# The second mixer of a two-layer decoder step in halves: v's statistics between in_u's low parts, out_c behind the first half

**Profiler page.** The page is one execution under the profiler, slowest core; times in us unless marked ns, Lnnn a source line. Parts: engine busy times, 40 slices in busy tenths (PEclk is TensorE's granted clock), DMA queues, the critical chain, the costliest instruction groups (busy, mean ns, idle before and its releaser), DMA issues.

```text
span 440.2 us, 7309 instructions; the slowest of 8 cores (437.2 to 440.2 us)
## 1 busy us (share of the span) xinstructions
PE 366.5 (83%) x2321; PEld 269.0 (61%) x2321; DVE 297.4 (68%) x413; ACT 243.1 (55%) x300; POOL 36.9 (8%) x94
## 2 busy tenths in 40 slices
PE   1454999987766999989999997857958999999992
PEld 0132679855435778867776464644736878878781
DVE  1327678774526888787885546754777789899764
ACT  1104572673306697786783336415335897888842
POOL 8630007500000000000000000000000000000000
PEclk9985999999966999999999679968886999999996
DMA  7999999999999999999999999999999999999981
GB/s 226 328 339 331 346 345 339 350 299 322 340 339 342 341 345 342 346 337 336 319 351 337 351 343 342 343 341 334 341 332 333 348 339 339 342 342 337 336 280 49
DMA packets 20879, 143.86 MB, mean 327 GB/s; under 512 B 2481, under 2 KB 2737, under 8 KB 3817
## 3 DMA queue, kind: packets, MB, share of 16 engines
q1 hardware_dynamic: 20426, 142.75, 95.7%
q0 software_dynamic: 272, 0.38, 0.2%
q10 hardware_dynamic: 144, 0.26, 0.2%
HBM read 142.48 MB, written 0.90 MB: 326 GB/s over the span
## 4 chain that ended last, share of the span: by engine, by line
DMA 56%; PE 29%; DVE 7%; issue 3%; ACT 2%; SPq 1%; DVEq 0%; ACTq 0%
DMA raw<-in_stream 56%; PE psum L615 24%; DVE w_lo L1037 2%; PE psum L538 1%; SPq L387 1%; PE psum L788 1%; PE psum L513 1%; ACT w_hi L818 1%; PE psum L630 1%; PE psum L552 1%; DVE h_lo L1131 0%; PE psum L567 0%; DVE x L1147 0%; DVE h L1124 0%; DVE h L1247 0%
## 5 line engine op out<-in xcount | busy, mean ns | idle before, releaser
L1037 DVE TENSOR_TENSOR w_lo<-raw,w_hi 128x1024 fp32r<-128x1024 f32 x172 | 203.0, 1221 | 57.8 <-ACT w_hi L818 52.1
L818 ACT ACTIVATE w_hi<-raw 128x1024 fp32r<-128x1024 f32 x172 | 175.6, 1054 | 94.7 <-DMA raw<-in_stream 61.2
L615 PE MATMUL psum<-w_hi,h_hi 128*128 128x512 f32 x248 | 103.8, 418 | 31.3 <-DVE w_lo L1037 31.0
L615 PE MATMUL psum<-w_lo,h_hi 128*128 128x512 f32 x248 | 100.7, 406 | 0.0
L615 PE MATMUL psum<-w_hi,h_lo 128*128 128x512 f32 x248 | 100.3, 404 | 0.0
L615 PEld LDWEIGHTS psum<-w_hi,h_hi 128*128 128x128 f32 x248 | 49.2, 198 | 51.1 <-issue 41.2
L538 PE MATMUL psum<-raw,cT 128*32 128x256 f32 x720 | 53.0, 439 | 25.0 <-DMA raw<-in_stream 25.0
L615 PEld LDWEIGHTS psum<-w_hi,h_lo 128*128 128x128 f32 x248 | 48.9, 197 | 11.0
L615 PEld LDWEIGHTS psum<-w_lo,h_hi 128*128 128x128 f32 x248 | 49.2, 198 | 9.5
L538 PEld LDWEIGHTS psum<-raw,cT 128*32 128x32 f32 x720 | 23.7, 122 | 51.1 <-issue 42.1
L615 PE MATMUL psum<-w_hi,ft_hi 128*128 128x512 f32 x96 | 38.6, 402 | 3.4 <-DVE w_lo L1037 3.3
(11 more groups left out here) (138 smaller groups left out, 275.1 us busy)
## 6 DMA issues: line engine op xcount, KB each, us to landing
raw<-in_stream SPq DMA_DIRECT2D x133, 1024.0 KB, 9.3
raw<-in_stream SPq DMA_DIRECT2D x2, 512.0 KB, 8.4
x<-in_x SPq DMA_DIRECT2D x1, 512.0 KB, 7.6
ws_t<-in_ws_t SPq DMA_DIRECT2D x1, 512.0 KB, 26.3
w_pool<-in_w_pool SPq DMA_DIRECT2D x1, 256.0 KB, 23.6
out_y<-xn SPq DMA_DIRECT2D x1, 256.0 KB, 2.4
out_y<-xn ACTq DMA_DIRECT2D x1, 256.0 KB, 2.7
slot<-in_slot SPq DMA_DIRECT2D x1, 197.0 KB, 33.9
```

Source lines behind the costliest of these rows:

```text
L615: mm = nc.tensor.matmul(out[:, b, :], act[a][:, k0 + kk, :], w[c][:, piece * BANK:(piece + 1) * BANK], start=(first and kk == 0 and i == 0 ...
L818: sc.activation(w_hi[:, (2 * s + half) % HALVES, :], raw[:, n % RING, half * D:(half + 1) * D], ACT.Copy)\
L1037: dv.tensor_tensor(w_lo[:, buf, :], raw[:, n % RING, half * D:(half + 1) * D], w_hi[:, buf, :].bitcast(F32), ALU.subtract).then_inc(lo_rea ...
```

**Old kernel.**

- time, median of 3 runs: 442.38 us (440.28 to 444.77)
- profiled execution: 441.72 us, span of its slowest core 440.2 us (437.2 to 440.2)
- busy in the span: PE 366.5 us (83%), DVE 297.4 (68%), ACT 243.1 (55%), POOL 36.9 (8%)
- DMA: mean 327 GB/s; 99% to 100% busy in the stretches from 230 to 420 us
- chain that ended last: DMA 56%, PE 29%, DVE 7%, issue 3%, ACT 2%
- issue to landing of a block: 9.3 us; of the last block's halves 8.4 us
- granted TensorE clock: 0.72 in 292 to 307 us, 0.84 in 307 to 332, 0.85 in 332 to 352, 1.00 from 352 to 428

**Task.**

```python
def odd_mixer(h, w_in, g_v, b_v, w_s, b_s, w_out):      # layer 1; D_C = 1024, 8 heads of 128
    z = h @ w_in
    u, v = z[..., :D_C], z[..., D_C:]
    v = layernorm(v, g_v, b_v)                          # mean and variance over all 1024 columns
    ws = (w_s * tril)[:, :L, :L]
    s = einsum('hts,bnshd->bnthd', ws, vc) + b_s        # one 128x128 product a head
    y = u * s
    return y @ w_out, v

def trunk(...):
    for l in range(2):
        sh1, sc1, gt1, sh2, sc2, gt2 = adaln(c, w_ada[l], b_ada[l])      # silu(c) @ w_ada + b_ada
        h = rmsnorm(x, g_mix[l]) * (1 + sc1) + sh1
        out = even_mixer(h, ...) if l == 0 else odd_mixer(h, ...)
        x = x + gt1 * out
        h = rmsnorm(x, g_ffn[l]) * (1 + sc2) + sh2
        x = x + gt2 * (square(relu(h @ w_ffn1[l])) @ w_ffn2[l])
    return rmsnorm(x, g_final), ...
```

**Change tried.** The statistics of v go on VectorE between the low parts of in_u's second and third blocks, and on ScalarE the root of the variance goes between the high parts of in_u's third and fourth blocks. v is finished in two halves of 512 columns, each with its own signal; the heads' product and u's product with it follow in halves, and so do u's transposes. Two, not three, blocks of ada SH2 stand ahead of the transposes and two behind them. out_c begins with y's first transposed half and waits for the second before its third block. On ScalarE the high parts of the first ffn1 block go behind both norm pieces, where each half stood behind one.

```diff
 (gpsimd)
-            pool.wait_ge(v_ready, 1)
+            pool.wait_ge(v_ready, 2)
 (tensor)
-            pe.wait_ge(v_ready, 1)
             for i in range(HEADS):
+                if i % 4 == 0:
+                    pe.wait_ge(v_ready, i // 4 + 1)
                 mm = nc.tensor.matmul(out[:, i // 4, i % 4 * P:(i % 4 + 1) * P], ws_t[:, i, :], v[:, i * P:(i + 1) * P],
                                       start=True, stop=True, skip_group_check=True)
+                if i == 3:
+                    mm.then_inc(spatial_half, 1)
             give("spatial", mm)
             gate(1, GT1, 2)
-            ada(1, SH2, 0, 3)
-            pe.wait_ge(y_ready, 1)
+            ada(1, SH2, 0, 2)
             for b in range(2):
+                pe.wait_ge(y_ready, b + 1)
                 transposes(("yt", b), [u[:, k * P:(k + 1) * P] for k in range(4 * b, 4 * b + 4)], P)
-            ada(1, SH2, 3, 4)
-            piece_ready(("yt", 1))
-            projection("out_c", (h_hi, h_lo))
+            ada(1, SH2, 2, 4)
+            piece_ready(("yt", 0))
+            projection("out_c", (h_hi, h_lo), lambda: piece_ready(("yt", 1)))
 (scalar)
-            four_hi("in_u")
+            four_hi("in_u", 0, 3)
             std(N_V)
+            four_hi("in_u", 3, 4)
...
             norm_pieces_hi(N_FFN1, 0)
-            half_hi(("ffn1", 1, 0, 0), 0)
             norm_pieces_hi(N_FFN1, 1)
-            half_hi(("ffn1", 1, 0, 0), 1)
-            ffn_hi(1, 1, AHEAD)
+            ffn_hi(1, 0, AHEAD)
 (vector)
             gate(1, GT1, 2)
-            four_lo("in_u")
-
+            four_lo("in_u", 0, 2)
             full(dve, "in_v")
             variance(N_V, [at("in_v")[:, b, :] for b in range(2)])
-            own.step(dv.tensor_scalar(v[:, :], wide(at("in_v")), stat[:, N_V, 12:13], inverse_root(N_V),
-                                      ALU.subtract, ALU.mult))
-            own.after()
-            dve.sem_inc(freed("in_v"), 1)
-            own.step(dv.tensor_tensor(v[:, :], v[:, :], g_v, ALU.mult))
-            own.after()
-            dv.tensor_tensor(v[:, :], v[:, :], b_v, ALU.add).then_inc(v_ready, 1)
-            full(dve, "spatial")
+            four_lo("in_u", 2, 4)
+
+            rstd = inverse_root(N_V)
+            for b, cols in enumerate((FIRST, SECOND_BANK)):
+                own.step(dv.tensor_scalar(v[:, cols], at("in_v")[:, b, :], stat[:, N_V, 12:13], rstd,
+                                          ALU.subtract, ALU.mult))
+                own.after()
+                if b == 1:
+                    dve.sem_inc(freed("in_v"), 1)
+                own.step(dv.tensor_tensor(v[:, cols], v[:, cols], g_v[:, cols], ALU.mult))
+                own.after()
+                dv.tensor_tensor(v[:, cols], v[:, cols], b_v[:, cols], ALU.add).then_inc(v_ready, 1)
             dve.wait_ge(u_ready, 1)
             for i in range(HEADS):
+                if i == 0:
+                    dve.wait_ge(spatial_half, 1)
+                elif i == 4:
+                    own.after()
+                    dve.sem_inc(y_ready, 1)
+                    full(dve, "spatial")
                 cols = slice(i * P, (i + 1) * P)
                 own.step(dv.scalar_tensor_tensor(u[:, cols], at("spatial")[:, i // 4, i % 4 * P:(i % 4 + 1) * P],
                                                  slot[:, C_BS + i:C_BS + i + 1], u[:, cols], ALU.add, ALU.mult))
```

More of the change, by code:

```diff
@@ L340, in decoder_step @@
         u_ready, v_ready, y_ready = sem("u_ready"), sem("v_ready"), sem("y_ready")
+        spatial_half = sem("spatial_half")
         out_ready = [sem(f"out_ready{b}") for b in range(2)]
```

**After the run.** Run time stayed within half a per cent, up by 0.19%.

The changed kernel is a little slower: 442.65 us against 441.55 us (medians of 22 runs each). The ratio, with one disturbed run of 454.83 us left out, is 1.0019 with a 95% interval of 1.0010 to 1.0028, which is 0.8 us. In the profiled executions the median span of the eight cores is 440.2 us against 438.35 us; the longest is 440.9 us (core 7) against 440.2 us (core 4).

A forecast was written before the change was run, and what follows sets the result against it. It took the end as bound by the weight-block stream and the compute close behind, with compute lagging where the change acts. Sum: 442.38 - 1.4 (transposes) + 0.3 (ScalarE's order) = 441.3 us; 8 times in 10 between 438.8 and 443.3.

The forecast's parts named there:

- the mixer: Second mixer: statistics leave the serial chain, heads' product begins near 287.6 instead of 291.79, out_c ends 5.3 us earlier.
- ScalarE's order: Before ffn1: ScalarE's first ffn1 high part stands behind the second norm piece, giving back about 0.3 us.
- the stream swallows it: Behind out_c: block 98 lands only at about 321.5 us, so the stream takes back most of out_c's 5.3 us.
- a saving of 1.4 us at the transposes: Transposes before ffn1: they start near 322.5 instead of 323.95 us, saving 1.4 us, not 5.3.
- 0.9 us for block 98's matmuls: Last ada block before the transposes: its 16 matmuls take 0.9 us after landing at about 321.5 us.
- its strongest way to the other side: TensorE idle before ffn1 lowers the clock longer, or in_u low parts and split v cost over 1.2 us: 443.5 us.
- the ffn stages pass on what is left: Ffn stages, bound by compute and behind the landings all along, pass the remaining saving to the end: 441.3 us.
- the forecast's 2.5 us: Kernel's end: last stream pieces, issued near 420.7, land 8.4 us later, so at most about 2.5 us can be had.

**Why the prediction was wrong.**

**The outcome.** The prediction gave 441.3 us, 0.24% under the 442.38 us that it started from, with a range of 438.8 to 443.3. The 442.65 us measured lie in the range, but the change went the other way: it made the kernel 0.19% slower (interval 0.10 to 0.28%).

**Main cause.** out_c, the mixer's output projection, ended 4.5 us earlier (315.97 -> 311.51 us, median of eight cores), and nearly all of it became waiting: between out_c and the transposes for ffn1 TensorE now waits 5.4 us in all (median) where it waited 1.2, each time for a block of ada weights to land. With the longer idle time TensorE's granted clock fell to 0.50, the 1.2 GHz level, on seven of eight cores, so that the last ada block took 1.94 us instead of 1.07 and the transposes behind it 1.97 instead of 1.09; with the new order on ScalarE and a VectorE gap, the way from that block's first matmul to ffn1's first grew from 8.64 to 10.65 us. With 12 unused matmuls before each of the last three ada blocks and ScalarE's order put back, the rest of the change kept, this way was 8.99 us and the kernel took 0.9987 (0.9977 to 0.9997) of the time before, against 1.0019 (1.0010 to 1.0028) for the change. That is shown for the two together; how they share the lost time is not.

**Right in kind, short in size: the mixer.** It forecast that the statistics fit between the low parts, that the heads' product starts about 4 us earlier, as soon as v's first half is ready, and that out_c starts and ends 5.3 us earlier. Over the cores (medians) the product started 3.4 us earlier, out_c started 5.0 us earlier (303.95 -> 298.93 us) and ended 4.5 us earlier. The step that it missed: the product writes into the region of PSUM, TensorE's accumulators, that held in_v, and VectorE frees it only behind the first operation on v's second half. So the product started 1.19 us after v's first half was ready, on core 7 at 288.86 instead of 287.67 us.

**Right: the stream swallows it.** It placed the landing of block 98, the last ada block ahead of the transposes, at 321.5 us from the spacing of the DMA issues; after the change TensorE took it up at 321.51 us (median). That the numbers agree so well is partly luck: the forecast's own sum, 419.94 - 32 x 3.08, gives 321.4, and on the core and trace that it was taken from the block had landed at 320.85 us. With this block moved behind the transposes, ffn1 started 7.05 us behind the block's first matmul instead of 10.65.

**Wrong: a saving of 1.4 us at the transposes.** This step failed: over the cores the transposes started 1.3 us later, not 1.4 us earlier (321.97 -> 323.30 us, median). The forecast compared with core 4, the slowest core, where TensorE had reached the five ada blocks late, at 319.24 us, and did not wait for a landing. There they did start earlier, by 0.85 us (323.95 -> 323.10). On the other seven cores TensorE already waited for block 98, for 0.6 to 2.1 us, and there an earlier out_c saves nothing. Core 4 was late at least in part through its clock: 0.50 in 292 to 300 us, where the other cores had 0.73 to 0.90. Looking at one more core would have shown it.

**Wrong: 0.9 us for block 98's matmuls.** The second failed step, and the one that turned a nought into a loss: the duration was read where TensorE came straight out of out_c, at the full clock. After the change the block comes out of three waits (1.72, 1.88 and 1.80 us on core 7), with 1 to 2 us of matmuls between them, and runs at half the clock: +0.86 us up to the transposes and +0.46 us to VectorE's first operation. The prediction had this mechanism as its strongest way to the other side (with 443.5 us), but gave it no term in its sum and spoke only of the clock around ffn1's start. There it cost nothing more: from ffn1's first matmul it took 5.7 us before and 4.9 us after until the matmuls ran at the full clock (median). The Trainium skill says under "TensorE: Matmul & The Clock Gate", Part 1, "What's actually happening", that a hardware block sets the clock by how busy TensorE has been recently; the trace agrees, at 0.50 and 1.00 in the same stretch of the changed kernel and of the one with unused matmuls.

**Right in size: ScalarE's order.** The high part of ffn1's first block now comes behind both pieces of h. The forecast cost was 0.3 us; the traces show 0.33, and putting the order back alone made the way from block 98 to ffn1 0.35 us shorter (10.30 us). Its time, 1.0012 of the kernel before (0.9990 to 1.0034), can't be told from that of the changed kernel.

**Missed: a gap on VectorE.** Ahead of its second scaling step, which makes the input h of ffn1 from the transposed rows, VectorE stands still for 0.62 us instead of 0.26. The transposes that it reads have long ended (1.7 us before it on core 0). The gap is there on all eight cores of the changed kernel and of the six variants of it that were profiled, at either clock, and on none of the kernel before. What makes it is open; moving code between program positions was not tried.

**Wrong: "the ffn stages pass on what is left".** The forecast took them as bound by compute and passed the whole saving on to the end. They were not bound by compute all along: ScalarE waited for landings there on seven of eight cores before (2.3 to 11.1 us), and on none in the changed kernel. So they pass on little of an earlier start. Of the 2.0 us lost in front of them 0.7 came back (ffn stages 96.29 -> 95.63 us), which is part of why the time grew by only 0.8 us. And when block 98, with 12 unused matmuls before each of the two blocks ahead of it and ScalarE's order put back, went behind the transposes, ffn1 started 2.4 us earlier than in the kernel with 12 before each of the last three; the stages lasted 1.9 us longer and the time did not move (0.9990, 0.9979 to 1.0001, against 0.9987). The stream is the floor: from the landing of its last piece to the end of the program it took 9.3 us (median) in both of these kernels, 9.6 before and 10.9 in the changed kernel, where compute lags. On core 4 before it was 11.0 us, so about 1.8 us could be had there by faster compute; the forecast's 2.5 us had no sum behind it. From 230 to 420 us the stream moved about 340 GB/s on each core before, its DMA engines 99 to 100% busy. The Trainium skill ("HBM Reference", Specifications (TRN2)) puts the share of one of two streaming cores at about 358 GB/s; by that, as an estimate, the stream runs within about 5% of what it could have.

**Left open.** In the one profiled execution of each, block 98 lands 0.6 us later after the change (320.74 -> 321.38 us, median) and the last issue is 0.7 us later. One execution of each can't tell a cost of the change from the scatter. That the kernel with 12 unused matmuls and ScalarE's order put back is even a little faster than the one before may be because no core lags behind the wait any more, as core 4 did (440.2 us, the others 437.2 to 438.7); this is argued, not shown. The changed kernel and this one were each compared with the kernel before, in separate sets of runs, and not with each other.

**What to carry to other kernels.**

Before you count an earlier finish as a gain, find the next thing that waits for a transfer and look at it on several cores: if most cores already wait there, the gain is nought. Then ask what the longer wait does to TensorE's clock, because the work right behind the wait may run at half the clock and sit on the path. If nothing useful can fill the wait, a few unused matmuls can keep the clock, but they must end before the landing: with ScalarE's order put back in both, 1.5 us of them before each block gave 0.9987 of the time before, and 2.8 us of them 1.0016. And when a step is split so that the next can start on its first half, look at every buffer that the next one writes: here it still had to wait for the second half to let go of one.

**What the hardware showed that was not expected.**

- In the changed kernel TensorE waited 0.8 to 2.3 us at a time, with 1 to 2 us of ada matmuls between the waits, and then ran the whole of block 98 at the 1.2 GHz level (1.93 to 1.94 us) on seven of eight cores. With about 1.5 us of unused matmuls in each gap, and waits of 0.3 to 2.0 us left before block 98, it took 1.07 us on seven of eight. In the kernel before, where it came out of out_c later and waited once or twice, up to 2.1 us, the block took 1.07 us on each of the seven cores that waited for it.
- VectorE's gap of 0.62 us at the same instruction on all cores, with nothing in the profile that it waits for, came with the new program and stayed whatever TensorE did.
